# Four merge gate blocks multiplied inside the triangular inversion of a two-block network

**Profile.** How to read it: one execution, slowest core, us unless ns; L and a number is a source line. 1 busy time by engine, 2 the same in 40 slices (tenths; PEclk the granted TensorE clock), 3 DMA queues, 4 the chain that set the end, 5 groups by cost and what they waited for, 6 DMA issues and landing times.

```text
span 2358.7 us, 31179 instructions
## 1 busy us (share of the span) xinstructions
PE 2235.5 (95%) x13168; PEld 1177.9 (50%) x13168; DVE 981.9 (42%) x1815; ACT 504.0 (21%) x909; POOL 31.8 (1%) x34
## 2 busy tenths in 40 slices
PE   8999999999999989998999999899999997899797
PEld 2443454444443335756444433337884445686545
DVE  6569543211112117985011112136752443545574
ACT  3276000211111102142111111111112321113601
POOL 0000000000000000000000000000000003000000
PEclk9999999999999999999999999999999999999999
DMA  8623436799999995284999999962221221122152
GB/s 315 225 72 123 167 130 245 287 424 428 428 427 427 427 418 215 83 343 172 401 429 427 427 428 427 427 250 72 88 91 53 81 68 34 45 81 80 65 194 72
DMA packets 73526, 565.94 MB, mean 240 GB/s; under 512 B 11081, under 2 KB 12105, under 8 KB 40683
## 3 DMA queue, kind: packets, MB, share of 16 engines
q1 hardware_dynamic: 64928, 540.33, 57.0%
q10 hardware_dynamic: 7596, 20.47, 2.3%
q0 software_dynamic: 864, 3.15, 0.3%
HBM read 547.67 MB, written 14.68 MB: 238 GB/s over the span
## 4 chain that ended last, share of the span: by engine, by line
PE 71%; DVE 12%; DMA 11%; ACT 3%; issue 3%; SPq 0%; ACTq 0%; DVEq 0%
PE bank L223 70%; DMA experts<-in_exp_w 6%; DMA fast_w<-in_w_in 2%; DMA wring<-in_w_small 2%; PE bank L226 1%; DMA cf_wmod<-in_w_mod 1%; DVE cf_y L2128 1%; DVE scores L3631 0%; DVE residual L1846 0%; ACT wring L1774 0%; ACT scores L3683 0%; DVE scores L3650 0%; DVE fast_s L2386 0%; DVE fast_s L2383 0%; DVE fast_s L2384 0%
## 5 line engine op out<-in xcount | busy, mean ns | idle before, releaser
L223 PE MATMUL bank<-normed,wring 128*128 128x512 f32 (+2 forms) x960 | 382.2, 581 | 0.7 <-ACT normed L381 0.5
L223 PE MATMUL bank<-experts,wring 128*64 128x512 f32 x1632 | 359.7, 594 | 14.8 <-DMA experts<-in_exp_w 14.7
L1809 DVE TENSOR_TENSOR squares<-squares,bank 128x512 f32<-128x512 f32 x32 | 22.0, 688 | 662.0 <-ACT squares L1803 662.0
L223 PEld LDWEIGHTS bank<-normed,wring 128*128 128x128 f32 (+1 forms) x960 | 159.0, 182 | 184.4 <-issue 174.4
L223 PEld LDWEIGHTS bank<-experts,wring 128*64 128x64 f32 x1632 | 115.2, 137 | 251.5 <-issue 228.1
L223 PE MATMUL bank<-experts,hs_t 128*64 128x512 f32 (+1 forms) x832 | 169.8, 562 | 0.4
L223 PE MATMUL bank<-rms,y 128*128 128x512 f32 x256 | 122.9, 604 | 4.5 <-DVE residual L1846 4.5
L1846 DVE SCALAR_TENSOR_TENSOR residual<-bank,mods,residual 128x512 f32<-128x512 f32 x128 | 96.1, 751 | 73.0 <-PE bank L223 65.8
L1803 ACT ACTIVATE squares<-bank 128x512 f32<-128x512 f32 x32 | 19.1, 597 | 482.9 <-PE bank L223 482.9
L223 PEld LDWEIGHTS bank<-experts,hs_t 128*64 128x64 f32 x832 | 58.1, 137 | 105.6 <-issue 98.6
L223 PE MATMUL bank<-proj 64*64 64x64 f32 (+1 forms) x1936 | 76.9, 233 | 17.8 <-issue 17.1
(11 more groups left out here) (648 smaller groups left out, 2854.5 us busy)
## 6 DMA issues: line engine op xcount, KB each, us to landing
experts<-in_exp_w SPq DMA_DIRECT2D x146, 2048.0 KB, 20.8
spare<-in_exp_w SPq DMA_DIRECT2D x20, 2048.0 KB, 21.5
normed<-in_exp_w SPq DMA_DIRECT2D x20, 2048.0 KB, 20.7
wring<-in_w_in SPq DMA_DIRECT2D x44, 512.0 KB, 3.8
wmod<-in_w_mod SPq DMA_DIRECT2D x16, 1024.0 KB, 6.2
residual<-in_w_mod SPq DMA_DIRECT2D x16, 1024.0 KB, 7.3
cf_wmod<-in_w_mod SPq DMA_DIRECT2D x16, 1024.0 KB, 9.7
fast_w<-in_w_in SPq DMA_DIRECT2D x30, 512.0 KB, 4.3
```

Of the source, the lines that this page charges most:

```text
L223: return self.nc.tensor.matmul(out, lhsT, rhs, start=start, stop=stop, skip_group_check=True)
L1809: k.vec(v.tensor_tensor(m.hs[:, e, :], m.hs[:, e, :], k.bank[3 - 2 * e][:, :], ALU.mult), f"{m.name}.hs{i}.{e}")
```

**Old kernel.**

| | us |
|---|---|
| median of three runs (lowest, highest) | 2357.98 (2357.31, 2359.30) |
| the profiled execution's own time | 2359.99 |
| its span, first to last instruction | 2358.7 |
| TensorE busy | 2235.5 (95%) |
| VectorE busy | 981.9 (42%) |
| ScalarE busy | 504.0 (21%) |
| inversion, 1969.8 to 2028.7 | 58.9, TensorE busy 36.99 |
| recurrence, 2028.7 to 2121.0 | 92.3, TensorE busy 92.28 |
| norms and keys, 2121.0 to 2172.9 | 51.9, TensorE busy 49.46 |

**Task.**

```python
def hybrid_layer(x, ...):
    h = rmsnorm(x, norm_gain)
    proj = h @ w_in                       # 7956 columns, the last 4 x 1024 are "merge"
    ys = (gated_deltanet(...), spatial_gating(...), rwkv7_time_mix(...), native_sparse_attention(...))
    gates = jnp.split(jax.nn.sigmoid(merge), 4, axis=-1)
    mixed = gates[0] * (ys[0] @ w_branch[0])
    for i in range(1, 4):
        mixed = mixed + gates[i] * (ys[i] @ w_branch[i])
    return x + mixed @ w_out
```

```python
t_inv = lax.linalg.triangular_solve(eye + a_mat, eye, left_side=True, lower=True, unit_diagonal=True)
u = t_inv @ (v * beta[..., None]);  w = t_inv @ (kb * jnp.exp(gc)[..., None])
def step(state, xs):
    v_new = u_n - w_n @ state
    o_n = q_n @ state + attn_n @ v_new
    state = state * jnp.exp(gl_n)[..., None, None] + jnp.swapaxes(k_n, -1, -2) @ v_new
```

**Change tried.** Four plain blocks (17 to 20) are now multiplied inside the inversion, in sixteen steps between calls of `products_tensor`. Block 21 and four pairs follow in the recurrence, in the same four steps a chunk. Behind it only the plain blocks 30 and 31 are left. So there are four pairs instead of six, and 24 plain blocks instead of 20. As filler needs banks 3 and 7, group 3 has its rows in bank 6, and the four transposed updates share banks 4 and 5, with waits for VectorE to have read what was there before. ScalarE's four sigmoids and stores stand between its copies. All other uses of `bank[p]` and `bank[4 + p]` go through the two tables, and `filler` is passed down; the diff leaves these out.

```diff
--- before.py
+++ after.py
@@ -2478,8 +2478,8 @@
 ORDER = [NPROJ + 8 * q + m for m in range(KD) for q in range(4)]
-EARLY, FAST = 17, 18
-NFAST = 6
+EARLY, INSIDE, FAST = 17, 4, 22
+NFAST = 4
 LATE = FAST + 2 * NFAST
@@ -2686,7 +2686,7 @@ def gates_vector(k, g):
-    yield from steps_of(4 * EARLY)
+    yield from steps_of(4 * (EARLY + INSIDE))
@@ -3128,6 +3128,8 @@
 STAYS = 0
+ROWS_BANK = (0, 1, 2, 6)
+TURNED_BANK = (4, 5, 4, 5)
@@ -3184,65 +3186,77 @@ def turned_blocks_tensor(k, d, p):
     t.wait_ge(*k.at(f"lv0.below{p}"))
+    if p == 3:
+        t.wait_ge(*k.at("lv0.tm1"))
     if p != STAYS:
         for r, o in zip(HALVES, solved(p)):
-            k.mm(k.bank[4 + p][o, :], k.con("i64")[r, :], lt[r, p, :])
+            k.mm(k.bank[TURNED_BANK[p]][o, :], k.con("i64")[r, :], lt[r, p, :])
...
-def levels_tensor(k, m, d):
+def levels_tensor(k, m, d, filler):
...
     def third(lv, p):
         t.wait_ge(*k.at(f"lv{lv}.mm{p}"))
-        return f"lv{lv}.u{p}", 4 + p, d.tt[:, p, :], d.mm[:, p, :], solved(p), True
+        t.wait_ge(*k.at(f"lv{lv}.tm{p - 2}" if p >= 2 else f"lv{lv - 1}.tm{p + 2}"))
+        return f"lv{lv}.u{p}", TURNED_BANK[p], d.tt[:, p, :], d.mm[:, p, :], solved(p), True
...
     for p in range(4):
         turned_blocks_tensor(k, d, p)
+    next(filler)
     products_tensor(k, first(1, 0))
     products_tensor(k, first(1, 1))
     products_tensor(k, second(1, 0))
+    next(filler)
     for lv in range(1, LEVELS - 1):
         products_tensor(k, third(lv, 0), first(lv, 2))
         products_tensor(k, second(lv, 1), third(lv, 1))
+        next(filler)
         products_tensor(k, second(lv, 2), first(lv, 3))
         products_tensor(k, first(lv + 1, 0), third(lv, 2))
+        next(filler)
         products_tensor(k, second(lv, 3), first(lv + 1, 1))
         if lv + 1 < LEVELS - 1:
             products_tensor(k, second(lv + 1, 0), third(lv, 3))
         else:
             products_tensor(k, third(lv, 3))
+        next(filler)
     lv = LEVELS - 1
     products_tensor(k, second(lv, 1), first(lv, 2))
+    next(filler)
     products_tensor(k, second(lv, 2), first(lv, 3))
+    next(filler)
     products_tensor(k, moved(lv, STAYS), second(lv, 3))
...
-def levels_scalar(k, m, d):
+def levels_scalar(k, m, d, filler):
     s = k.nc.scalar
     for lv in range(1, LEVELS):
         for p in range(4):
             s.wait_ge(*k.at(f"lv{lv}.m{p}"))
-            k.act(s.copy(d.mm[:, p, :], k.bank[p][:, :]), f"lv{lv}.mm{p}")
+            k.act(s.copy(d.mm[:, p, :], k.bank[ROWS_BANK[p]][:, :]), f"lv{lv}.mm{p}")
+            for _ in range(((0, 2, 1, 0) if lv == 1 else (1, 1, 1, lv == LEVELS - 1))[p]):
+                next(filler)
...
@@ -3903,7 +3917,7 @@ def second_vector(k, m):
     filler = gates_vector(k, m.gates)
-    for _ in range(4 * EARLY):
+    for _ in range(4 * (EARLY + INSIDE)):
         next(filler)
```

More of the change, by code:

```diff
@@ L3192, in turned_blocks_tensor @@
         for r in HALVES:
-            ins = k.mm(k.bank[p][r, c], lt[r, p, c], k.con("i64")[r, :])
+            ins = k.mm(k.bank[ROWS_BANK[p]][r, c], lt[r, p, c], k.con("i64")[r, :])
     ins.then_inc(*k.up("tensor", f"lv0.turned{p}"))
-def levels_tensor(k, m, d):
+def levels_tensor(k, m, d, filler):
     t = k.nc.tensor
@@ L3202, in first @@
         t.wait_ge(*k.at(f"lv{lv - 1}.tm{p}"))
-        return f"lv{lv}.m{p}", p, d.lt[lv % 2][:, p, :], d.tm[:, p, :], solved(p), True
+        return f"lv{lv}.m{p}", ROWS_BANK[p], d.lt[lv % 2][:, p, :], d.tm[:, p, :], solved(p), True
     def second(lv, p):
         t.wait_ge(*k.at(f"lv{lv}.mm{p}"))
-        return f"lv{lv}.t{p}", p, d.mm[:, p, :], d.tt[:, p, :], HALVES, True
+        return f"lv{lv}.t{p}", ROWS_BANK[p], d.mm[:, p, :], d.tt[:, p, :], HALVES, True
     def third(lv, p):
         t.wait_ge(*k.at(f"lv{lv}.mm{p}"))
-        return f"lv{lv}.u{p}", 4 + p, d.tt[:, p, :], d.mm[:, p, :], solved(p), True
+        t.wait_ge(*k.at(f"lv{lv}.tm{p - 2}" if p >= 2 else f"lv{lv - 1}.tm{p + 2}"))
+        return f"lv{lv}.u{p}", TURNED_BANK[p], d.tt[:, p, :], d.mm[:, p, :], solved(p), True
     def moved(lv, p):
@@ L3215, in moved @@
         for r, o in zip(HALVES, OTHERS):
-            k.mm(k.bank[p][o, :], k.con("i64")[r, :], d.tt[r, p, :])
-        return f"lv{lv}.t{p}", p, d.mm[:, p, :], d.tt[:, p, :], OTHERS, False
+            k.mm(k.bank[ROWS_BANK[p]][o, :], k.con("i64")[r, :], d.tt[r, p, :])
+        return f"lv{lv}.t{p}", ROWS_BANK[p], d.mm[:, p, :], d.tt[:, p, :], OTHERS, False
     for p in range(4):
         turned_blocks_tensor(k, d, p)
+    next(filler)
     products_tensor(k, first(1, 0))
@@ L3258, in levels_vector @@
         if p != STAYS:
-            k.vec(v.tensor_tensor(fm3(d.tt[:, p, :], NCH), fm3(k.bank[4 + p][:, :], NCH), eye, ALU.add))
-        k.vec(v.tensor_tensor(fm3(d.tm[:, p, :], NCH), fm3(k.bank[p][:, :], NCH), eye, ALU.add), f"lv0.tm{p}")
+            k.vec(v.tensor_tensor(fm3(d.tt[:, p, :], NCH), fm3(k.bank[TURNED_BANK[p]][:, :], NCH), eye, ALU.add))
+        k.vec(v.tensor_tensor(fm3(d.tm[:, p, :], NCH), fm3(k.bank[ROWS_BANK[p]][:, :], NCH), eye, ALU.add), f"lv0.tm{p}")
     for lv in range(1, LEVELS - 1):
@@ L3264, in levels_vector @@
             v.wait_ge(*k.at(f"lv{lv}.u{p}"))
-            k.vec(v.tensor_tensor(d.tt[:, p, :], d.tt[:, p, :], k.bank[p][:, :], ALU.add))
-            k.vec(v.tensor_tensor(d.tm[:, p, :], d.tm[:, p, :], k.bank[4 + p][:, :], ALU.add), f"lv{lv}.tm{p}")
+            k.vec(v.tensor_tensor(d.tt[:, p, :], d.tt[:, p, :], k.bank[ROWS_BANK[p]][:, :], ALU.add))
+            k.vec(v.tensor_tensor(d.tm[:, p, :], d.tm[:, p, :], k.bank[TURNED_BANK[p]][:, :], ALU.add), f"lv{lv}.tm{p}")
     lv = LEVELS - 1
@@ L3270, in levels_vector @@
             v.wait_ge(*k.at(f"lv{lv}.t{p}"))
-            k.vec(v.tensor_tensor(d.tt[:, p, :], d.tt[:, p, :], k.bank[p][:, :], ALU.add))
+            k.vec(v.tensor_tensor(d.tt[:, p, :], d.tt[:, p, :], k.bank[ROWS_BANK[p]][:, :], ALU.add))
     v.wait_ge(*k.at(f"lv{lv}.t{STAYS}"))
-    k.vec(v.tensor_copy(d.tt[:, STAYS, :], k.bank[STAYS][:, :]))
+    k.vec(v.tensor_copy(d.tt[:, STAYS, :], k.bank[ROWS_BANK[STAYS]][:, :]))
 def chunks_tensor(k, m, d, filler):
@@ L3788, in second_tensor @@
     fence(k, "prepared", "tensor")
-    levels_tensor(k, m, d)
+    levels_tensor(k, m, d, filler)
     fence(k, "inverse", "tensor")
@@ L3820, in second_scalar @@
     fence(k, "prepared", "scalar")
-    levels_scalar(k, m, d)
+    levels_scalar(k, m, d, filler)
     fence(k, "inverse", "scalar")
```

**After the run.** The kernel needs nearly the same time, 0.23% more.

The changed kernel takes 2363.14 us (median of 20 runs, 2360.18 to 2368.83), the kernel before 2357.88 (20 runs, 2353.55 to 2363.43). The ratio is 1.0023, 95% interval 1.0016 to 1.0030: **+5.4 us, slower by 0.23%**. The forecast was +3.2, with 2352 to 2369 as its range. The profiled execution of the changed kernel took 2360.18 us, the shortest of its twenty.

What follows compares the result with a forecast made beforehand. It took the inversion's idle TensorE time for waits on its own instructions, TensorE being nearly full at norms and keys. +12.5 - 0.8 - 8.5 = +3.2 us gave 2361.2 us, range 2352 to 2369.

Steps and rivals of the forecast that it cites:

- Levels: Inversion: sixteen filler steps, 30.7 us of work, fill about 19 us of stalls; stage 71.3 us, +12.5 (+10.5 to +16).
- issue: Inversion: TensorE waits on nothing the profile shows, 19.8 us before, taken as waiting for its program; forecast under 4 us.
- the turned block's wait: Inversion: turned block of p=3 waits for VectorE to leave bank 5, 0.35 us (0 to 1).
- Rival 2: Inversion: gaps are waits for data that steps do not fill; +21.8 us, 2379.8 us, stage over 85; chance 0.04.
- rival 3: Inversion: weight loads and stores delay instruction fetches; +6 us over the forecast, 2367 us, stage 75 to 80; chance 0.12.
- Recurrence: Recurrence: its first step may keep the full clock after a dense inversion; -0.8 us (0 to -1.6).
- Norms, keys, attention: Behind the recurrence: 24.2 us of steps go, chain gains 11.1, clock costs 2.5; -8.5 us (-11 to -5).
- its price of the clock: Behind the recurrence: idle TensorE may drop to the lower clock; +2.5 us in all (0 to +6), compression 0.6.
- The second round of VectorE's scores: Attention: sign that this round starts 54 to 60 us behind the recurrence's end, before 65.4.
- Rival 4: Norms and keys: TensorE ends last, so all 24.2 us come out; -12.5 us, 2345.5 us; chance 0.12.

Runs made afterwards that it cites:

- e2: Kernel before, each short product cut from 16 weight loads and 16 multiplications to 2 and 2, same columns; inverts nothing any more; 2340.93 us, one run.
- e1: Kernel before with only the changed kernel's bank tables and their waits, no filler step moved; 2362.43 us, one run.
- e5: Changed kernel plus multiplications whose result nobody reads, filling TensorE's idle stretches behind the recurrence; 2363.72 us, ratio 1.0024 to before.
- e11: Second profile of the changed kernel with idle multiplications and the gelu's table loaded ahead of its wait; 2370.67 us, one run.
- both edits together: Changed kernel plus idle TensorE multiplications behind the recurrence and a one-column gelu ahead of ScalarE's wait for the compression; 2363.71 us, ratio 1.0019 to before.
- half the dose: Changed kernel with two plain blocks (8 steps) instead of four in the inversion, one pair instead of two taken out behind the recurrence; 2352.10 us, ratio 0.9976 to before.

**Why the forecast was right, and where its terms were not.**

- **Levels, +12.5: right.** +12.4 to +12.7 between the profiles, busy 67.66 as added up, "issue" 1.6 where under 4 was asked (and 1.2 worked out), the turned block's wait 0.6 for 0.35, packets 4.4 us apart. Removing the instructions with the columns kept removes the gaps (`e2`), which carries the explanation; that the banks cost 1.2 us at most is shown too (`e1`), where the forecast had 0.35 for the turned block's wait and nothing for the rest. Rival 2 would have given over 85 us, rival 3 packets 5 us apart; both are out.
- **Recurrence, -0.8: -1.65 in the profiles, half of it chance.** Both profiles of before start it at the lower clock and both of the changed kernel don't (1.98 for the first step instead of 3.62). But of the other kernels with the changed inversion `e5` and `e11` start at the lower clock, and of those with the old rows of work `e1` and `e2` do not. Of six profiles with the changed order four took 88.4 us, of three with the old one (`e1` among them) one did: over many executions the term is likely nearer to the -0.8.
- **Norms, keys, attention, -8.5: the mis-sized term.** Measured -4.5 and -5.7 to the first profile of before. The chain was right as far as data goes: the compression started 38.9 us behind the end of the recurrence (38.0 in the second profile), where 38.5 to 40 was forecast, and both edits together on a full clock reach -10.0 where -11.1 was worked out. What was wrong was its price of the clock: "I take 0.6" of 0 to 3.9 for the compression. It takes 7.04 in both profiles of the changed kernel, 3.1 more. A term was missing besides: the table's load, which before had stood behind a sigmoid and ran ahead of the compression's end, now waits for it, 1.3 us. -8.5 + (3.1 - 0.6) + 1.3 = -4.7; the other pieces of the chain lie within 1 us of what was worked out. (The forecast's own clock prices, 0.85, 0.6, 0.8 and 0.5, add up to 2.75, not to the 2.5 that it took.) The second round of VectorE's scores, at 61.0 us instead of 54 to 60, is the same miss.
- Rival 4 is out: of 24.2 us of steps 18.5 to 19.7 came back as idle time or slow clock. That half the dose gave a shorter tail (232.2) than the full one (234.0 and 235.2) fits this: with the second pair's steps left in, the clock was 1.00 up to the compression's end.
- The sum of these three stages by the mean of two profiles of either kernel: +12.5 - 1.65 - 5.6 = +5.3, against +5.4 measured. So close a fit is in part luck. With -0.8 for the recurrence it would be +6.1, and the whole spans of the four profiles differ by -0.75 only: the preparation (-1.35) and what lies ahead of it (-4.8), which the change leaves alone, came out shorter in the changed kernel's two. The first filler step falls anywhere between 1779.2 and 1788.3 us over the fourteen profiles.

**What to carry to other kernels.**

Count instructions in a stage of short matrix products before reading its gaps as waits for data: gaps of one length between bursts of one number of records, with one packet of the instruction queue to each burst, were the program arriving here. Full-size work from elsewhere fits in them at a fraction of its price, but only up to the sum of the gaps; eight to twelve steps of 1.74 us cost 0.5 to 0.9 us each and the next four 1.4 to 1.6. Take the work from where that engine is the bound (the preparation, 1.3 to 1.5 us a step), not from where it covers another engine's latency and holds the clock. And before a last filler is taken from a chain, look what stood in its shadow: a table load or a clock that the filler had kept.

**What the runs showed of the hardware that was not expected.**

- The compression, 128 multiplications of 64x31, began at the lower clock right behind a stretch in which TensorE was busy 12.27 of 15.4 us with full tiles. It takes 7.04 us there and 3.92 at the upper level.
- ScalarE's table for the gelu was not loaded while the engine waited 18.58 us for its semaphore, only when the wait was over: 1.28 us on the chain. With one column of gelu ahead of the wait it was loaded 18.6 us before its use.
- The same instructions in the same order took 62.9 us and 65.9 us in two kernels that differ only in what runs ahead of them and behind, with 3.1 and 6.0 us of "issue".
- TensorE ran 355 multiplications of 64 columns and 356 weight loads in 9.1 us ahead of the first gap, 78 instructions a microsecond, and then 256 every 4.0 us. The packet of each burst moved about 1 us into it, not in the gap.
